# Paired 256-wide matmuls in a gated delta-rule encoder block, and an output gate computed transposed

**Trace summary.** The page is one execution under the profiler, slowest core; times in us unless marked ns, Lnnn a source line. Parts: engine busy times, 40 slices in busy tenths (PEclk is TensorE's granted clock), DMA queues, the critical chain, the costliest instruction groups (busy, mean ns, idle before and its releaser), DMA issues.

```text
span 8792.0 us, 136262 instructions; the slowest of 8 cores (8731.1 to 8792.0 us)
## 1 busy us (share of the span) xinstructions
PE 5163.4 (59%) x29406; PEld 2810.3 (32%) x29406; DVE 4379.9 (50%) x12297; ACT 3688.5 (42%) x10669; POOL 1914.8 (22%) x3317
## 2 busy tenths in 40 slices
PE   2244654564474465457346545676477755878777
PEld 1022432342242233225224323454133322333333
DVE  3545555565565555556455555666122213454444
ACT  3334544453454454445445444555122213353433
POOL 0011221222222223122222222333100002232322
PEclk9565655665565565556556556555798887889899
DMA  4231111101111121110111112000511124343443
GB/s 136 76 115 44 68 35 49 63 21 58 54 53 49 44 73 30 49 58 31 58 49 59 44 44 78 6 2 6 114 39 43 48 56 47 60 44 65 40 66 59
DMA packets 316371, 468.64 MB, mean 53 GB/s; under 512 B 226896, under 2 KB 253264, under 8 KB 281808
## 3 DMA queue, kind: packets, MB, share of 16 engines
q1 hardware_dynamic: 88032, 387.98, 12.6%
q0 software_dynamic: 227568, 71.94, 7.8%
HBM read 481.47 MB, written 50.33 MB: 60 GB/s over the span
## 4 chain that ended last, share of the span: by engine, by line
PE 42%; DVE 17%; issue 17%; ACT 13%; POOL 5%; DMA 4%; DVEq 1%; ACTq 0%; SPq 0%; POOLq 0%
PE pbig L161 27%; PE psm L161 12%; DVE arena L214 8%; ACT arena L186 8%; DVE arena L189 5%; POOL arena L189 4%; PE pbf L165 3%; ACT arena L219 3%; ACT L186 3%; DVE arena L203 1%; DMA arena<-ffn_down 1%; DMA arena<-hT_d 1%; POOL arena L203 1%; DVE arena L220 1%; DMA arena<-w_in 1%
## 5 line engine op out<-in xcount | busy, mean ns | idle before, releaser
L161 PE MATMUL pbig<-arena 128*128 128x512 bf16 (+3 forms) x13482 | 3460.8, 384 | 1816.7 <-POOL arena L189 498.8
L189 POOL TENSOR_TENSOR arena<-arena 128x128 bf16<-128x128 bf16 (+1 forms) x2424 | 1379.9, 594 | 6003.6 <-ACT arena L186 2536.9
L161 PEld LDWEIGHTS pbig<-arena 128*128 128x128 bf16 (+1 forms) x13482 | 1435.6, 113 | 3447.8 <-issue 2705.5
L161 PE MATMUL psm<-arena 128*128 128x128 bf16 (+3 forms) x13108 | 1979.6, 254 | 788.0 <-DVE arena L189 244.7
L214 DVE SCALAR_TENSOR_TENSOR arena<-arena 128x512 f32<-128x512 f32 (+1 forms) x1632 | 1336.2, 828 | 718.6 <-ACT arena L219 385.5
L161 PEld LDWEIGHTS psm<-arena 128*128 128x128 bf16 (+1 forms) x13108 | 1229.8, 118 | 1334.9 <-issue 1053.3
L165 PE MATMUL pbf<-arena 128*128 128x128 bf16 x2816 | 632.2, 275 | 1014.6 <-DVE arena L189 401.2
L186 ACT ACTIVATE arena<-arena 128x128 bf16<-128x128 f32 (+5 forms) x1344 | 601.7, 452 | 1160.8 <-DVE arena L189 503.0
L189 DVE TENSOR_TENSOR arena<-arena,pbig 128x128 bf16<-128x128 bf16 (+2 forms) x1486 | 508.0, 353 | 1081.2 <-PE pbig L161 763.6
L186 ACT ACT_TABLE_LOAD x468 | 600.4, 1283 | 863.2 <-DVE arena L214 359.2
L219 ACT CAST arena<-psm 128x128 bf16<-128x128 f32 x2825 | 682.7, 269 | 349.8 <-PE psm L161 305.1
(11 more groups left out here) (40 smaller groups left out, 2467.5 us busy)
## 6 DMA issues: line engine op xcount, KB each, us to landing
arena<-hT_d SPq DMA_DIRECT2D x264, 1024.0 KB, 4.9
arena<-ffn_up POOLq DMA_DIRECT2D x176, 256.0 KB, 5.1
arena<-x SPq DMA_DIRECT2D x64, 512.0 KB, 3.9
x_d<-arena SPq DMA_DIRECT2D x32, 512.0 KB, 2.9
arena<-x_d SPq DMA_DIRECT2D x32, 512.0 KB, 4.1
out<-arena SPq DMA_DIRECT2D x32, 512.0 KB, 2.9
arena<-w_in POOLq DMA_DIRECT2D x48, 256.0 KB, 5.7
hT_d<-arena SPq DMA_DIRECT2D x8, 1024.0 KB, 11.9
```

The source lines that it names most:

```text
L161: return self.op("pe", lambda t: t.matmul(out.ap, lhsT=lhsT.ap, rhs=rhs.ap, start=start, stop=stop), reads=lhsT.b + rhs.b + ([] if start e ...
L189: return self.op(eng, lambda v: v.tensor_tensor(out=out.ap, in0=a.ap, in1=b.ap, op=op), reads=a.b + b.b, writes=out.b)
```

**Timings so far.**

| what | value |
|---|---|
| time, median of 2 runs | 8807.17 us (8790.81 to 8823.53) |
| profiled execution | 8793.51 us, span of its slowest core 8792.0 us |
| spans of the 8 cores | 8731.1 to 8792.0 us |
| PE busy | 5163.4 us, 59% of the span |
| DVE busy | 4379.9 us, 50% |
| ACT busy | 3688.5 us, 42% |
| POOL busy | 1914.8 us, 22% |
| chain that ended last | PE 42%, DVE 17%, issue 17%, ACT 13%, POOL 5%, DMA 4% |

**Task.**

```python
q, k, v = silu(dwconv(h @ w_qkv));  q, k = l2norm(q) / sqrt(128), l2norm(k)
for direction in (forward, backward):            # own beta and decay g
    G = cumsum(g) within a chunk;  decay = exp(min(G_i - G_j, 0))
    L = strict_lower(beta k k^T * decay)
    w, u = solve(I + L, [beta k exp(G), beta v]) # triangular, unit diagonal
    attn = (q k^T) * decay
    per chunk: v_new = u - w S;  o = exp(G) q S + attn v_new
               S = exp(G_last) S + (k exp(G_last - G))^T v_new
o = rmsnorm(o_fwd + o_bwd) * dn_norm_w * silu(h @ w_z)
y_dn = o @ dn_out
```

**Modification.** A second ring, `sm2`, hands out 256-wide PSUM tiles with their two halves, over the same six banks as `sm` and with its own counter. In preparation, k times k and k times q become one matmul with q and k as a two-part right side. In the repeated squaring, M and Q lie side by side in one 256-wide tile, and one matmul with MT as weights gives both the next M and the update of Q; one squaring without Q comes ahead of the loop. ACT copies M out of the left half and DVE adds the right half to Q. The diagonal product goes from POOL to DVE. The gate z is computed transposed, 512 tokens wide with w_z as weights, and is multiplied in after the transposes of the normalised output, which therefore first goes through a bf16 copy `on_tok`.

```diff
@@ -402,6 +402,9 @@
             if sm_on_big:
                 sm_t, sm_bufs = sm_t + list(pbig_t), sm_bufs + bigb
             sm = Ring([T(t[:, j * 128:(j + 1) * 128], sm_bufs[i]) for j in range(4) for i, t in enumerate(sm_t)])
+            sm2 = Ring([(T(t[:, j * 256:(j + 1) * 256], sm_bufs[i]), T(t[:, j * 256:j * 256 + 128], sm_bufs[i]),
+                         T(t[:, j * 256 + 128:(j + 1) * 256], sm_bufs[i])) for j in range(2) for i, t in enumerate(sm_t)])
+            psum_sets.sm2 = sm2
             bfbuf = [Buf("pbf%s%d" % (tag, i), True) for i in range(len(pbf_t))]
             bfs = Ring([T(t[:, j * 128:(j + 1) * 128], bfbuf[i]) for j in range(8) for i, t in enumerate(pbf_t)])
             bfb = Ring([T(t[:, :], bfbuf[i]) for i, t in enumerate(pbf_t)])
@@ -576,6 +579,7 @@
         Sbf = [A.alloc([128, 128], BF16, "Sbf%d" % d) for d in range(2)]
         ssn = A.alloc([128, NT], F32, "ssn")
         junk128 = A.alloc([128, 128], BF16, "junk128")
+        on_tok = A.alloc([128, NT, 128], BF16, "on_tok")
         pre = A.alloc([128, S + 4], F32, "pre")
         pre_b = [Buf("pre%d" % i) for i in range(8)]
         accs = Ring([A.alloc([128, 512], F32, "acc%d" % i) for i in range(2)])
@@ -594,9 +598,14 @@
             d = {}
             for nm in ("diag", "tmpE", "u", "tmpo"):
                 d[nm] = A.alloc([128, 128], F32, "%s_%d" % (nm, i))
-            for nm in ("E2", "N", "Nd", "attnT", "Ld", "Lo", "Qa", "Qb", "Ma", "Mb", "MTa", "MTb", "Xd", "nT1",
+            for nm in ("E2", "N", "Nd", "attnT", "Ld", "Lo", "MTa", "MTb", "Xd", "nT1",
                        "XT", "wT", "vnew"):
                 d[nm] = A.alloc([128, 128], BF16, "%s_%d" % (nm, i))
+            for ab in "ab":
+                pair = A.alloc([128, 256], BF16, "MQ%s_%d" % (ab, i))
+                d["M" + ab] = T(pair.ap[:, 0:128], Buf("M%s_%d" % (ab, i)))
+                d["Q" + ab] = T(pair.ap[:, 128:256], Buf("Q%s_%d" % (ab, i)))
+                d["MQ" + ab] = T(pair.ap, d["M" + ab].b + d["Q" + ab].b)
             return d
 
         shared_slots = [[mk_shared(d * NS + i) for i in range(NS)] for d in range(2)]
@@ -670,15 +679,14 @@
                         yield from conv_block(h, Xi, blk - 1, si)
                 yield from conv_block(h, Xi, 7, si)
             wz = wqkvz[3]
+            zflat = zs_l[si].ap.rearrange("p t e -> p (t e)")
             for blk in range(8):
                 hb_ = load_hblk(blk)
-                for tt in range(4):
-                    t = blk * 4 + tt
-                    ps = sm.next()
-                    for k in range(NKT):
-                        P.mm(ps, hb_[:, k, tt * 128:(tt + 1) * 128], wz[:, k, :], start=(k == 0), stop=(k == NKT - 1))
-                    P.act(T(zs_l[si].ap[:, t, :], [zs_b[si][t]]), ps, AF.Silu)
-                    yield
+                ps = big.next()
+                for k in range(NKT):
+                    P.mm(ps, wz[:, k, :], hb_[:, k, :], start=(k == 0), stop=(k == NKT - 1))
+                P.act(T(zflat[:, blk * 512:(blk + 1) * 512], zs_b[si][blk * 4:(blk + 1) * 4]), ps, AF.Silu)
+                yield
 
         def prep_tile(h, t, d, sh):
             ud = "up" if d == 0 else "lo"
@@ -692,17 +700,17 @@
             P.tr(pv, vt, mb["ident"])
             P.act(sh["vb"], pv, AF.Copy, scale=col(beta, d, t, h))
             yield
-            pkk = sm.next()
-            P.mm(pkk, kt, kt, True, True)
+            pboth, pqk, pkk = psum_sets.sm2.next()
+            si_ = cur["si"]
+            qk_rhs = T(qkv_all[si_].ap[:, 0:2 * S].rearrange("p (x s) -> p x s", x=2)[:, :, t * 128:(t + 1) * 128],
+                       [qkv_b[si_][0][t // 4], qkv_b[si_][1][t // 4]])
+            P.mm(T(pboth.ap.rearrange("p (x s) -> p x s", x=2), pboth.b), kt, qk_rhs, True, True)
+            P.tt("dve", sh["QK"], pqk, mb[ud + "_i"], ALU.mult)
             P.tt("dve", sh["KK"], pkk, mb[ud + "_s"], ALU.mult)
             yield
-            pqk = sm.next()
-            P.mm(pqk, kt, qt, True, True)
-            P.tt("dve", sh["QK"], pqk, mb[ud + "_i"], ALU.mult)
-            yield
 
         def local_gen(h, t, d, sh, ds):
-            P.ts("pool", ds["diag"], ident_f, col(GB, d, t, h), ALU.mult)
+            P.ts("dve", ds["diag"], ident_f, col(GB, d, t, h), ALU.mult)
             prow = sm.next()
             P.mm(prow, ones_f, ds["diag"], True, True)
             P.ts("dve", ds["tmpE"], prow, col(Gc, d, t, h), ALU.subtract, 0.0, ALU.min)
@@ -720,22 +728,34 @@
             P.tt("pool", ds["Qa"], mb["ident"], ds["Nd"], ALU.subtract)
             yield
             M, MT, Q = ds["Nd"], ds["Ld"], ds["Qa"]
+            pa = sm.next()
+            P.mm(pa, MT, M, True, True)
+            P.copy("act", ds["Ma"], pa)
+            pb = sm.next()
+            P.mm(pb, M, MT, True, True)
+            P.copy("dve", ds["MTa"], pb)
+            yield
+            M, MT = ds["Ma"], ds["MTa"]
             for lvl in range(1, 6):
-                nM, nMT = (ds["Ma"], ds["MTa"]) if lvl % 2 else (ds["Mb"], ds["MTb"])
+                nM, nMT = (ds["Mb"], ds["MTb"]) if lvl % 2 else (ds["Ma"], ds["MTa"])
                 nQ = ds["Qb"] if lvl % 2 else ds["Qa"]
-                pb = sm.next()
-                P.mm(pb, M, MT, True, True)
-                P.copy("act", nMT, pb)
                 if lvl < 5:
-                    pa = sm.next()
-                    P.mm(pa, MT, M, True, True)
-                    P.copy("dve" if lvl % 2 else "act", nM, pa)
-                yield
-                pq = sm.next()
-                P.mm(pq, nMT, Q, True, True)
-                P.tt("dve", nQ, Q, pq, ALU.add)
+                    pboth, p_m, p_q = psum_sets.sm2.next()
+                    rhs = ds["MQa"] if (lvl % 2 == 1) else ds["MQb"]
+                    P.mm(pboth, MT, rhs, True, True)
+                    P.copy("act", nM, p_m)
+                    P.tt("dve", nQ, Q, p_q, ALU.add)
+                    yield
+                    pb = sm.next()
+                    P.mm(pb, M, MT, True, True)
+                    P.copy("act" if lvl % 2 else "dve", nMT, pb)
+                    yield
+                else:
+                    pq = sm.next()
+                    P.mm(pq, MT, Q, True, True)
+                    P.tt("dve", nQ, Q, pq, ALU.add)
+                    yield
                 M, MT, Q = nM, nMT, nQ
-                yield
             Y = Q
             px = bfs.next()
             P.tr(px, Y, mb["ident"])
@@ -836,13 +856,15 @@
             P.tt("pool", osum, osum, T(dnw.ap.unsqueeze(1).broadcast_to([128, NT, 128]), dnw.b), ALU.mult)
             if h == 0:
                 dump("on0", T(osum.ap.rearrange("p t e -> p (t e)"), osum.b))
-            P.tt("dve", zst, osum, zst, ALU.mult)
+            P.copy("act", on_tok, osum)
+            zflat = T(zs_l[si].ap.rearrange("p t e -> p (t e)"), zs_b[si])
             for t8 in range(4):
                 pbk = bfb.next()
                 pv = T(pbk.ap.rearrange("p (a b) -> p a b", a=8), pbk.b)
                 for j in range(8):
-                    P.tr(pv[:, j, :], zst[:, t8 * 8 + j, :], mb["ident"])
-                P.copy("act" if t8 % 2 else "dve", T(onT_sb.ap[:, t8 * 1024:(t8 + 1) * 1024], onT_sb.b), pbk)
+                    P.tr(pv[:, j, :], on_tok[:, t8 * 8 + j, :], mb["ident"])
+                P.tt("dve", T(onT_sb.ap[:, t8 * 1024:(t8 + 1) * 1024], onT_sb.b), pbk,
+                     zflat[:, t8 * 1024:(t8 + 1) * 1024], ALU.mult)
             P.st("sp", d_on, onT_d[h], onT_sb)
 
         P.memset("pool", T(pre.ap[:, 0:PRE0], [pre_b[0]]), 0.0)
```

**Estimate beforehand.** The prediction took one fixed order on every engine, with short hand-overs PE, eviction, PE, to bound the per-head stage. Sum: 8807 - 60 - 110 - 100 - 60 + 60 + 190, about 8725 us, range 8500 to 8980.

**Outcome.** The kernel now needs 16.8% more time.

The changed kernel took 10276.1 us (median of 11 runs, 10252.0 to 10382.8) beside 8808.4 us for the kernel before in the same comparison. The ratio is 1.1677, with a 95% interval of 1.165 to 1.1705: 17% slower, where 8725 us had been forecast. In some executions the cores of one half of the chip show a lower granted clock and a longer time; ratios leave these out and medians do not, so the two can differ a little.

A forecast was written before the change was run, and what follows sets the result against it.

The forecast's parts named there:

- No engine is full, and one fixed order with hand-overs sets the pace: Per-head stage, about 720 us for each of eight heads: a removed instruction pays in part, a new wait costs everywhere.
- Two rings share six banks and PE meets banks still being read, and Q's update waits for ACT's copy: +190 us for both: PSUM banks in the per-head stage: both waits together cost 0.37 us per tile-direction, +190 us.
- The diagonal leaves POOL, for which PE idled 143.1 us: -100 us: Diagonal product: off POOL, where it took 632 ns and PE idled 143.1 us on psm tiles, -100 us.
- Five matmuls fewer for each tile-direction: -60 us: 512 tile-directions: five matmuls fewer, the paired one interpolated at 370 ns, 0.12 us saved each, -60 us.
- Preparation is a step shorter, so the tail loses about 11 steps: -110 us: Chain's tail, some 110 of 290 steps and 140 us per head: loses about 11 steps, -110 us.
- DVE takes the diagonal and an additional eviction: +60 us: DVE's added work: about 0.4 us per tile-direction, a third of it felt, +60 us.
- The transposed gate gives little: -60 us: Gate z: 64 wide matmuls for 256 narrow ones, little more than the first head's unhidden projection gained, -60 us.
- The strongest way to the slower side: Squaring: paired steps hold DVE 551 us, cuts give about 330, near 9030 us; slower by over 2% had chance 0.23.

**Why the prediction was wrong.**

**The main cause of the measured outcome is the second PSUM ring with a counter of its own over the same six banks.** In the changed kernel one counter for both rings took the ratio from 1.1677 to 1.0898, 7.8 of 16.8 points, and brought PE's waits for DVE's products and sums from 901.7 us back to 391.3 us (387.2 before). Added alone to the kernel before, without a wide tile and without one more instruction, the second counter made it 6.7% slower. One counter leads to each of the six banks in turn, which gives a reader five other tiles' time. (Only the 512-wide tiles of the projections have a ring of their own over two of the six, before and after.) Two counters that do not know of each other meet: counted in the order of PE's instructions, PE came back to a bank of the four 128-wide ones at once or after one other bank in 556 of 7518 cases, and in none before. Ahead of these 556 it stood idle 0.80 us on average, against 0.11 us where five or more other banks' turns lay between. It then stands still until a reader of that bank, which sits at its place in ACT's or DVE's queue, is through, and all that is queued on PE behind it stands still with it.

**The second cause is the diagonal product on DVE.** With it back on POOL the ratio fell by 5.4 points, to 1.1141; put on DVE alone in the kernel before it cost 2.9%. One counter and the product back on POOL together took away 12.9 of the 16.8 points.

Point by point:

- *No engine is full, and one fixed order with hand-overs sets the pace, so that a removed instruction pays in part and a new wait costs on all engines.* Right, and stronger than it was applied. PE lost 3584 matmuls, and the kernel became 17% slower at 51% PE busy instead of 59%.
- *Two rings share six banks and PE meets banks still being read, and Q's update waits for ACT's copy: +190 us for both.* The mechanism was named and badly mis-sized: this is the term that failed most. The counters alone were worth 7.8% of 8808 us, about 687 us. The forecast had taken 0.37 us for each of 512 tile-directions; the counters alone come to 1.3 us. PE stood for 0.90 us at one such place in the chain of the second head, and its waits for DVE's products and sums went from 315 to 880 in number, 514 us more in all, with the evictions behind them late in turn. The wait of the second reader looks like the smaller part, but was not measured by itself: the pair in two banks, with one matmul more each time, gave back 0.9 points net.
- *The diagonal leaves POOL, for which PE idled 143.1 us: -100 us.* Wrong in sign, and the second term that failed; it cost 5.4 points in the changed kernel, about 472 us. The step compared lengths (632 ns on POOL) and not places in a queue. The product has no input that must be waited for: the engine's idle time ahead of it was 0.0 us on POOL and on DVE. POOL reached it early, 0.64 us (median) ahead of the matmul, and PE waited 176.8 us for it in all. On DVE it takes 281 ns but stands behind the evictions ahead of it in the fixed order, many of which wait for PE; it was ready only 0.15 us ahead of the matmul in 454 of 512 cases, and PE waited 796.3 us. The Trainium skill, "TensorE: Matmul & The Clock Gate", section "Architectural detail: the array is 16× 32×32, not 1× 128×128", states that the queues of ACT and DVE are strictly first in, first out. The trace is in keeping with it: DVE had 0.0 us of idle time ahead of the 512 products, so it took each up straight behind what stood ahead of it.
- *Five matmuls fewer for each tile-direction: -60 us.* They are four, not five: one squaring of M, whose result nobody uses, is added (3584 fewer in all are 4 x 512 and 1536 of the gate). Nothing of the gain can be seen. With one counter and the diagonal back on POOL, the new loop still cost 2.6 points against the old one. A matmul with 256 columns took 383 ns on psm and 376 on pbig, near the 370 that had been interpolated; that length was right; that the matmuls saved would shorten the time was not.
- *Preparation is a step shorter, so the tail loses about 11 steps: -110 us.* Not seen either. With the old loop, one counter and the diagonal on POOL the kernel was 1.3% slower than before (0.3 to 2.4), though it had this shorter preparation. Counting steps supposed that a step keeps its length; with the same work in fewer steps it need not. PE's wait at its transposes for one kind of DVE product grew at the same time from 151.6 to 468.3 us.
- *DVE takes the diagonal and an additional eviction: +60 us.* DVE was busy 45% of the span after, against 50% before, so it was not short of throughput. The product's cost is in the queue wait above; the eviction's cost is somewhere in the loop's 2.6 points and was not measured by itself.
- *The transposed gate gives little: -60 us.* Taken alone into the kernel before, it cost 0.7% (8874.1 us), although PE had 1536 matmuls fewer. What it lost there was not separated.
- *The strongest way to the slower side, 2,048 paired steps holding DVE for ACT's whole copy, 9030 us.* It went the right way for what looks like a smaller reason, and did not reach half of what happened: 1468 us were lost, 222 were allowed for.

What stays open: what in the new loop costs the 1.7 points that are left of its 2.6 when the 0.9 from splitting the pair over two banks is taken off (the eviction of a last M that nobody uses, or the order of steps), how the last 1.3 are shared between preparation and gate (its interval is 0.3 to 2.4), and why the diagonal costs nearly twice as much in the changed kernel as in the one before. The second counter is not the reason for that: with one counter the product's return to POOL still gave 5.1 points (1.0898 to 1.0390). Nor was PE's clock separated from the waits: over the per-head stage the granted clock went from 0.59 to 0.55, and a matmul of 128 columns on a psm bank from 261 to 279 ns. Each of the losses above holds its own share of that.

**What to carry to other kernels.**

Where banks or buffers are handed out in turn, the distance between two uses of one is what hides its reader's latency; a second kind of tile over the same banks has to draw from the same counter, and the distances can be counted in the order of the program before anything is run. An operation that nothing holds back belongs on the engine that is early, not on the one that is fast: what counts for its consumer is when that queue comes to it. When a chain of hand-overs sets the pace, a cut in the number of instructions pays little, and the first question to a change is which engine it makes stand behind which other.

**What the runs showed of the hardware that was not expected.**

Moving one 128x128 float32 product from an engine that took 632 ns to one that took 281 ns went with 4.5 times as long a wait of its consumer in the changed kernel (796.3 us instead of 176.8). The granted clock of PE in the stretch with the chain alone was 0.50, the lower of its two levels (1.2 of 2.4 GHz), throughout, where it had been 0.58 before: PE was busy 54% there, before 77%. A changed choice of PSUM bank, with no instruction added or moved, was worth 6.7% of the time.
